# Moving the a side's one-hots of a routing stage from VectorE to GpSimd and ScalarE

## What was changed

GpSimd computes (number - key a) and then squares it in place, for every slot, as far ahead as the three buffers allow. ScalarE turns each square s into relu(-gate * s + gate), which is the gate where s is 0, and 0 where s is 1 or more; it takes -gate as its scale and gate as its bias, both one value a partition. VectorE makes `hot_b` alone. `kT` has a fourth row, -gate, and is rewritten only after ScalarE has gated the last slot of two dense tiles before.

```diff
-        kT = sb("kT", [P, 2, 3, P])
+        kT = sb("kT", [P, 2, 4, P])
...
@@ gpsimd
+            for i in range(ND * SLOTS):
+                d, n = divmod(i, SLOTS)
+                if n == 0:
+                    pool.wait_ge(kT_set, d + 1)
+                if i >= NO:
+                    pool.wait_ge(g_out, i - NO + 1)
+                o = oa[:, i % NO, :, :]
+                pool.tensor_tensor(o, number[:, :].unsqueeze(1).broadcast_to([P, GT, NK]),
+                                   kT[:, d % 2, 0, n * GT:(n + 1) * GT].unsqueeze(2).broadcast_to([P, GT, NK]), ALU.subtract)
+                pool.drain()
+                pool.tensor_tensor(o, o, o, ALU.mult).then_inc(oa_far, 1)
...
             def gate_a(i, d, n):
-                act.wait_ge(oa_hot, i + 1)
+                act.wait_ge(oa_far, i + 1)
+
                 for t in range(GT):
-                    m = act.activation(oa[:, i % NO, t, :], oa[:, i % NO, t, :], ACT.Copy, scale=kT[:, d % 2, 2, n * GT + t:n * GT + t + 1])
+                    col = n * GT + t
+                    m = act.activation(oa[:, i % NO, t, :], oa[:, i % NO, t, :], ACT.Relu, scale=kT[:, d % 2, 3, col:col + 1], bias=kT[:, d % 2, 2, col:col + 1])
                 m.then_inc(oa_set, 1)
...
             def keep_picks(d):
                 dve.wait_ge(made_t, d + 1)
-                dve.tensor_copy(kT[:, d % 2, :, :], psT[:, 0:3 * P].rearrange("p (j t) -> p j t", t=P)).then_inc(kT_set, 1)
-                dve.drain()
+                if d >= 2:
+                    dve.wait_ge(oa_set, (d - 1) * SLOTS)
+                dve.tensor_copy(kT[:, d % 2, 0:3, :], psT[:, 0:3 * P].rearrange("p (j t) -> p j t", t=P))
+                dve.tensor_scalar(kT[:, d % 2, 3, :], psT[:, 2 * P:3 * P], -1.0, None, ALU.mult)
+                dve.drain()
+                dve.sem_inc(kT_set, 1)
 
             def hot(i, d, n):
                 at = slice(n * GT, (n + 1) * GT)
                 if i >= NO:
                     dve.wait_ge(g_out, i - NO + 1)
-                for which, o, done in ((0, oa, oa_hot), (1, ob, ob_set)):
-                    dve.tensor_tensor(o[:, i % NO, :, :], number[:, :].unsqueeze(1).broadcast_to([P, GT, NK]),
-                                      kT[:, d % 2, which, at].unsqueeze(2).broadcast_to([P, GT, NK]), ALU.is_equal).then_inc(done, 1)
+                dve.tensor_tensor(ob[:, i % NO, :, :], number[:, :].unsqueeze(1).broadcast_to([P, GT, NK]),
+                                  kT[:, d % 2, 1, at].unsqueeze(2).broadcast_to([P, GT, NK]), ALU.is_equal).then_inc(ob_set, 1)
```

More of the change, by code:

```diff
@@ L1785, in routing @@
         hf_kept, sg_kept, halves_in = sem("hf_kept"), sem("sg_kept"), sem("halves_in")
-        oa_hot, oa_set, ob_set, g_out, g_kept = sem("oa_hot"), sem("oa_set"), sem("ob_set"), sem("g_out"), sem("g_kept")
+        oa_far, oa_set, ob_set, g_out, g_kept = sem("oa_far"), sem("oa_set"), sem("ob_set"), sem("g_out"), sem("g_kept")
         g_stored = [sem(f"g_stored{i}") for i in range(NS_)]
```

## The computation

```python
va, ia = lax.top_k(sa, PEER_TOPK)
vb, ib = lax.top_k(sb, PEER_TOPK)
cand = (va[..., :, None] + vb[..., None, :]).reshape(T, PEER_HEADS, PEER_TOPK * PEER_TOPK)
cand_idx = (ia[..., :, None] * PEER_NKEYS + ib[..., None, :]).reshape(T, PEER_HEADS, PEER_TOPK * PEER_TOPK)
top_s, pos = lax.top_k(cand, PEER_TOPK)
experts = jnp.take_along_axis(cand_idx, pos, axis=-1).reshape(T, PEER_HEADS * PEER_TOPK)
gates = jax.nn.softmax(top_s.astype(jnp.float32), axis=-1).reshape(T, PEER_HEADS * PEER_TOPK)
...
act = jax.nn.gelu(jnp.einsum('tkd,td->tk', expert_u[eb], xb), approximate=False)
return jnp.einsum('tk,tkd->td', gb * act, expert_v[eb])
```

## The kernel as it stood

| | before |
|---|---|
| median of 3 runs | 4261.16 us |
| the profiled execution | 4268.75 us |
| its span | 4266.7 us |
| busy over the span: TensorE / VectorE / ScalarE / GpSimd | 85% / 66% / 21% / 36% |
| the 64 slots of one-hots | from 1622 us to 2103 us |
| granted TensorE clock over the span, and over the 64 slots | 0.911 and 0.86 of full speed |

### One profiled run, no edit

One profiled execution on the slowest core, in us unless ns is written; L12 is line 12 of the kernel. 1 busy time (PEld: TensorE's weight loads), 2 busy tenths in 40 slices (PEclk: granted clock), 3 DMA queues, 4 the chain that ended last, 5 costly groups with the idle time before them and its releaser, 6 DMA issues.

```text
span 4266.7 us, 40506 instructions
## 1 busy us (share of the span) xinstructions
PE 3616.4 (85%) x13051; PEld 2002.0 (47%) x13051; DVE 2824.4 (66%) x5382; ACT 904.7 (21%) x1895; POOL 1547.8 (36%) x1376
## 2 busy tenths in 40 slices
PE   8799977888659588887488889999999899888995
PEld 1344434555445277887344344444444444444442
DVE  1223224566443157887688898878989888987787
ACT  0111114566412014545311101110011111111110
POOL 1000000000045100000066576656766666666675
PEclk9899986898879788998699999999999999999998
DMA  8211103111155355654399899999999999999997
GB/s 322 110 47 44 49 19 139 45 50 35 31 159 159 107 193 183 254 213 165 139 367 339 332 370 386 377 347 370 376 384 388 371 383 374 351 380 396 383 386 279
DMA packets 371494, 1045.52 MB, mean 245 GB/s; under 512 B 31197, under 2 KB 106013, under 8 KB 366114
## 3 DMA queue, kind: packets, MB, share of 16 engines
q0 software_dynamic: 179728, 649.93, 40.8%
q1 hardware_dynamic: 191570, 393.17, 25.7%
HBM read 975.47 MB, written 67.22 MB: 244 GB/s over the span
## 4 chain that ended last, share of the span: by engine, by line
DVE 17%; DMA 13%; PE 7%; POOL 6%; DVEq 4%; issue 3%; ACT 0%; SPq 0%; POOLq 0%; ACTq 0%
DMA pick_v<-in_expert_v,ids 10%; DVE acc L2420 8%; DVE e_junk L2404 5%; PE psY L2303 4%; DVEq L2415 4%; POOL pick_u L2230 3%; DMA e_u<-in_expert_u 3%; POOL pick_v L2238 3%; PE psH L2290 3%; DVE e_away L1717 1%; DVE e_found L1720 1%; DVE e_W L2369 0%; PE psU L2282 0%; DVEq L1683 0%; DVE e_spare L1678 0%
## 5 line engine op out<-in xcount | busy, mean ns | idle before, releaser
L2290 PE MATMUL psH<-XT,e_uT 128*128 128x512 f32 x2048 | 965.4, 613 | 85.5 <-ACT e_uT L2327 85.4
L2303 PE MATMUL psY<-e_v,e_W 128*128 128x512 f32 x2048 | 888.8, 596 | 20.2 <-DVE e_W L2369 20.2
L2420 DVE SCALAR_TENSOR_TENSOR acc<-pick_v,pick_w,acc 128x1024 f32<-128x1024 f32 x571 | 733.1, 1284 | 244.8 <-DMA pick_v<-in_expert_v,ids 203.6
L2230 POOL DMA_INDIRECT pick_u<-in_expert_u,ids x576 | 718.1, 1247 | 391.0 <-DVE pick_dot L2404 258.2
L2238 POOL DMA_INDIRECT pick_v<-in_expert_v,ids x576 | 666.5, 1157 | 292.3 <-issue 155.2
L2404 DVE CUSTOM_DVE_ANT_0 e_junk<-pick_u,x_rows 128x1024 bf16<-128x1024 f32 x576 | 702.0, 1219 | 25.0 <-DMA pick_u<-in_expert_u,ids 12.4
L2303 PEld LDWEIGHTS psY<-e_v,e_W 128*128 128x128 f32 x2048 | 391.1, 191 | 515.3 <-issue 489.3
L2290 PEld LDWEIGHTS psH<-XT,e_uT 128*128 128x128 f32 x2048 | 381.4, 197 | 475.8 <-issue 374.9
L406 PE MATMUL ps_p<-w_in_sb,hT 128*128 128x512 f32 x1008 | 440.6, 596 | 0.0
L2327 ACT ACTIVATE e_uT<-psU 128x512 f32<-128x512 f32 x256 | 149.7, 594 | 742.3 <-PE psU L2282 742.0
L406 PEld LDWEIGHTS ps_p<-w_in_sb,hT 128*128 128x128 f32 x1008 | 190.5, 191 | 231.1 <-issue 230.1
(11 more groups left out here) (441 smaller groups left out, 3953.7 us busy)
## 6 DMA issues: line engine op xcount, KB each, us to landing
w_query_sb<-in_w_query SPq DMA_DIRECT2D x36, 2048.0 KB, 8.6
e_u<-in_expert_u SPq DMA_DIRECT2D x128, 512.0 KB, 8.1
e_v<-in_expert_v SPq DMA_DIRECT2D x128, 512.0 KB, 9.7
G_d<-G_stage SPq DMA_DIRECT2D x16, 2048.0 KB, 9.8
e_g<-G_d SPq DMA_DIRECT2D x32, 1024.0 KB, 25.4
w_ada<-in_w_ada SPq DMA_DIRECT2D x12, 2048.0 KB, 8.3
w_in_sb<-in_w_in SPq DMA_DIRECT2D x1, 14368.0 KB, 42.3
pick_u<-in_expert_u,ids POOLq DMA_INDIRECT x576, 9.0
```

The costliest lines, as they stand in the source:

```text
L2230: pool.indirect_dma_start(gu[:, i % NGU, :], None, io["expert_u"][0], bass.IndirectOffsetOnAxis(ids[:, q % 2, j:j + 1], 0)).then_inc(pu_in ...
L2290: m = pe.matmul(psH[a % 2][:, :], uT[:, a % 2, j, :], XT[:, j, :], start=j == 0, stop=j == KD - 1)
L2303: m = pe.matmul(psY[i % NY][:, :], W[:, (b * NBK + t) % NW, k * P:(k + 1) * P], v[:, t, half_cols(half)], start=t == 0, stop=t == NBK - 1)
L2420: dve.scalar_tensor_tensor(out=sums_q, in0=gv[:, i % NGV, :], scalar=wgt[:, m % 2, o:o + 1], in1=sums_q, op0=ALU.mult, op1=ALU.add).then_i ...
```

## Timing with the edit

The kernel now needs 0.6% more time.

The change makes the kernel slower: 4292.54 us (median of 8 runs, 4282.78 to 4294.57) against 4265.46 us for the kernel before in the same comparison, a ratio of 1.006 with a 95% interval of 1.0049 to 1.0071. That is 27 us more. The forecast was 4236 us, with a range of 4200 to 4282 us; the measured time lies 10 us above the range.

The account below looks back on a forecast made before the run. VectorE was taken to bound the 64 slots; 12 us off each of three turns and 19.6 us off the last made 55 us, or 4206 us. Between that and about 4258 us with exclusion, it predicted 4236 us, range 4200 to 4282 us.

Parts of the forecast that it names:

- ScalarE's part of the change: ScalarE's gating of each slot: the prediction names no time for its new operation and has no term for it.
- The fourth row of kT: The new row -gate of kT: claimed to cost a microsecond or two in all.
- 55 us come off if the engines don't disturb each other: All four turns: 64 comparisons, 78.4 us, leave VectorE, of which 55 us show, giving 4206 us; chance of no disturbance 0.4.
- VectorE was taken to bound all 64 slots: Routing slots: VectorE busy 94.26 us of the last turn's 118 us, TensorE 58.63 us; TensorE's idle traced to VectorE's comparison.
- 12, 12, 12 and 19.6 us: Gain per turn: 12 us in each of three, where TensorE becomes the next bound, and all 19.6 us in the last.
- GpSimd and VectorE might exclude each other: SBUF reads of two-input operations: VectorE waits perhaps 0.6 us at each place, 20 us a turn, the whole gain; chance 0.6.
- about 4258 us: Upper of the two times between which the point was set; the exclusion's waits take the whole gain.
- the 4206 us without: Time if the engines don't disturb each other, with 55 us off; chance 0.4.
- Some 33 places a turn: VectorE's two-input operations that might wait 0.6 us each: 16 hot_b, 8 r_away, norms and sums of pairs.
- The way to a slower kernel that had been named: Exclusion with waits of a whole 1.2 us: 40 us a turn against 19.6 us saved, up to about 4300 us.
- GpSimd's two operations fit into a slot: GpSimd's subtraction and square: estimated 2.3 us each, some 4.7 us for both, inside a slot of 7.4 us.

## Review

### Why the prediction was wrong

**The main cause.** GpSimd's new work holds VectorE up, and that costs more than the move gives: 54 us against 39 us. ScalarE's longer gating adds 12 us, which makes the measured loss of 27 us. These three numbers are steps from the kernel before to the changed one over two kernels in between, so their sum is the loss by construction. The first step is the changed kernel with memsets for GpSimd's two reading operations and a plain scaled copy on ScalarE: 4225.77 us against 4264.58 us, 39 us faster than before. Putting the reads back takes it from 39 us faster to 16 us slower (4280.2 us), which is 54 us. Putting relu and bias back on ScalarE as well gives the change, 27 us slower, which is 12 us. The order of the steps does not matter: beside the memsets relu and bias cost 12 us too (4240.47 us against 4267.78 us, 27 us faster instead of 39), and from there the reads cost 54 us again. By the intervals of the ratios each step is good to some 7 to 11 us. That the two engines exclude each other is shown by itself too: with GpSimd's work run beside the old kernel on a tile that nobody reads, the kernel took 4367.13 us against 4267.78 us.

**The step that failed: ScalarE's part of the change had no price.** The sum had no term for it; ScalarE's new operation was taken as if it cost what the old one did. It takes 482 ns instead of 389 ns, 0.75 us for the eight of a slot (8 tokens). Alone in the old kernel it costs 19 us (4287.16 us against 4267.78 us), in the changed one 12 us. Relu without a bias leaves 389 ns and the time of before (4267.48 us against 4264.58 us), so it is the bias operand. The fourth row of kT, priced at a microsecond or two in all, takes VectorE 1.1 us.

The Trainium skill, "ScalarE: Activation LUTs", section "What ACT_TABLE_LOAD costs", gives about 93 ns for each per-partition pointer operand; the traces have 482 - 389 = 93 ns.

**The other step that failed: that 55 us come off if the engines don't disturb each other.** VectorE was taken to bound all 64 slots of one-hots. By the kernel with memsets and plain copy 39 us came off, its four turns (16 slots each) being shorter by 9.7, 7.4, 9.3 and 13.4 us where 12, 12, 12 and 19.6 us had been reckoned. In the last turn VectorE's kept instructions are 5.5 us longer than before, because posf, a small conversion, waits for the memsets; with that the 19.6 us are nearly accounted for. In the first three turns 26 us came off of 36, with 5.3 to 5.5 us of such growth in each; how much of the missing 10 us that explains is not shown. What the traces do show is that the path there changes engine inside a turn, which VectorE's share of busy time hid. The waits of the kernel before, from 1622 to 2103 us (total, times, longest):

```profile
PE psG L1926 <- ACT hot_a L1982: 118.9, 39, 8.2
...
ACT hot_a L1982 <- DVE hot_a L2060: 105.4, 30, 8.4
DVE kT L2052 <- PE r_psT L1918: 20.9, 3, 7.2
```

Only in 30 of 64 slots does ScalarE wait for VectorE's comparison, and at every turn's end VectorE itself waits some 7 us for TensorE. Between lies a stretch where TensorE's queries set the pace, here in the kernel before (start, end, length, TensorE's busy time first):

```profile
1650.00:1660.00 10.00, 10.00 (x92) 10.00 (x91) 9.12 (x28) 4.61 (x13) 0.00 (x0) 1.00 0.72 250
1660.00:1670.00 10.00, 10.00 (x92) 10.00 (x91) 8.48 (x29) 4.61 (x12) 0.00 (x0) 1.00 0.62 223
```

Counting a turn's slots from 0, slots 3 to 5 and 11 to 13 of each of the first three turns take 9.6 to 10 us before, after, and in the relieved kernels alike (but for one of 11.1 us after, where the clock was low). Behind each such stretch TensorE catches up at ScalarE's pace, which is where the bias is paid: these slots (6, 7, 14) take 3.6 to 3.7 us with 389 ns and 4.4 to 4.5 us with 482 ns.

**That GpSimd and VectorE might exclude each other, at about the price of the whole gain.** Right, in mechanism and in size, and weighted too low. With it the prediction had about 4258 us, 52 us over the 4206 us without; the runs show 54 us. The point of 4236 us lies between the two cases because the exclusion had a chance of only 0.6. From 4258 us to the measured 4292.5 us it is 12 us for ScalarE, 16 us for the relief that fell short, 2 us for the exclusion, and 4 us because the kernel before took 4265.46 us in this comparison and not 4261.16 us.

That the waits came out so close was partly luck. Some 33 places a turn had been counted at 0.6 us, 80 us in all; VectorE's kept instructions grew by 78.9 us in the four turns, but in part at other places. The 32 away operations, the subtractions of two inputs right behind posf, had been counted and never waited. posf, one input of 16 columns, had not been counted and grew by 13 us. The 64 comparisons that stayed grew by 26 us, 0.4 us each, and the 18 operations of the norms by 25 us, 1.4 us each. The way to a slower kernel that had been named, waits of a whole 1.2 us and up to about 4300 us, did not come about: the waits are half of that, and the measured time comes near 4300 us by ScalarE's part and the short relief. The 54 us are the price of GpSimd's reads; what its writes cost through posf is still inside the 39 us.

The Trainium skill, "SBUF — State Buffer", section "Who interferes with whom", says that a VectorE instruction with two SBUF inputs contends with a GpSimd one that reads SBUF and not with one that only writes, that one in a 2-port mode contends with GpSimd, and that tensor_scalar can enter such a mode. The runs agree: the comparison hot_b takes 1628 ns beside reads and 1225 ns beside memsets, and posf, a tensor_scalar, takes 587 ns beside reads and 722 ns beside memsets against 173 ns alone. Which mode posf ran in no trace shows.

**That GpSimd's two operations fit into a slot.** Right: 4.7 us had been estimated, and the trace has 2.25 + 2.36 = 4.6 us with waits, 3.8 us without. That the engine had time said nothing about what its reads do to the other.

### What to carry to other kernels

Work moved from VectorE to GpSimd can be paid back in waits of what VectorE keeps, above all when GpSimd reads SBUF. Count the VectorE instructions that run meanwhile and can wait, not their time: here comparisons, norms and sums of pairs, all with two inputs, and the small tensor_scalar posf waited up to a whole GpSimd operation (1.9 us) however short they were, while maxima, index searches and reductions kept their lengths. Price every engine that the change touches, ScalarE's added operand too. And before crediting a relief, look at which slots wait for the relieved engine; a wait of that engine itself at the end of a round is a sign that another one holds the path.

### What was not expected of the hardware

- A tensor_scalar of 16 columns, uint32 to f32, took 173 ns alone, in the mean 587 ns beside GpSimd's reads and 722 ns beside its memsets, while a two-input tensor_tensor of 1,024 columns beside memsets kept its 1225 ns.
- A GpSimd tensor_tensor of 128 x 1,024 f32 takes 1.89 us undisturbed, also with broadcast inputs, and a memset of it 0.95 us.
- A wait of these two engines for each other stands in no column of waits: it is inside the recorded duration (hot_b 1.22 us alone and up to 2.91 us, GpSimd's operations 1.89 us and up to 2.99 us).
- What follows a fall of the clock pays for it. In the profiled execution of the changed kernel, in the third turn, TensorE was busy only 3.22 of the 5 us ahead of its queries, and ran them at 0.50 of full speed, the lower of its levels of 1.2 and 2.4 GHz:

```profile
1960.00:1965.00 5.00, 3.22 (x22) 3.25 (x22) 4.27 (x21) 3.85 (x10) 3.98 (x3) 0.82 0.00 0
1965.00:1970.00 5.00, 5.00 (x25) 5.00 (x25) 4.49 (x17) 0.29 (x1) 3.89 (x2) 0.50 0.01 2
1970.00:1975.00 5.00, 5.00 (x25) 5.00 (x25) 4.34 (x20) 0.00 (x0) 0.00 (x0) 0.50 0.01 3
1975.00:1980.00 5.00, 5.00 (x24) 5.00 (x25) 4.63 (x7) 2.19 (x6) 0.00 (x0) 0.50 0.18 35
1980.00:1985.00 5.00, 5.00 (x46) 5.00 (x45) 4.55 (x7) 2.38 (x5) 3.91 (x2) 0.97 0.99 370
```

That turn is 139.0 us where the two before it are 132.6 and 132.4 us. The execution with relu and bias alone in the old kernel shows the same (138.6 us after 132.1 and 130.1 us); in the other five experiments the third turn doesn't stand out. How many of the timed runs have it is not known, so some of the 27 us of the change may be this. The price of the bias does not rest on it: of the two kernels with memsets neither has it, and the one with relu and bias is longer by 4.8, 3.0, 4.6 and 0.7 us in its turns; and the kernel with relu and bias alone is 6.3 us longer than before in each of its first two turns. There its granted clock is 0.88 and 0.91 against 0.91 and 0.93 before, so a part of the price may be paid by the clock; no run separates the two. Why it fell in these two executions and not elsewhere stays open.
